# One token sum in DRAM instead of two, with the accumulating scatters one after the other

## The diff under test

The second sum in DRAM (y_dram[1]) goes, with the four stores that cleared it, its loads at the end and the four additions on GpSimd. Both kinds of block add to the one sum that is left. Ahead of each scatter GpSimd waits until the scatter of the block before, of the other u, has landed; this wait stands behind the gather of a later block and ahead of the copy of the scatter's indices. At the end VectorE waits for the load of a tile of the sum alone.

```diff
-        y_odd = Region(ring_at).take(LT_, D)
...
-        y_dram = [nc.dram_tensor(f"token_outputs_{u}", (L, D), F32, kind="Internal").ap() for u in range(2)]
+        y_dram = nc.dram_tensor("token_outputs", (L, D), F32, kind="Internal").ap()
...
             for t in range(LT_):
-                sp.dma_start(y_all[:, t], y_dram[0][t * P:(t + 1) * P, :]).then_inc(s_yl[t], 16)
-                sp.dma_start(y_odd[:, t], y_dram[1][t * P:(t + 1) * P, :]).then_inc(s_yl[t], 16)
+                sp.dma_start(y_all[:, t], y_dram[t * P:(t + 1) * P, :]).then_inc(s_yl[t], 16)
...
-            for t in range(LT_):
-                pool.dma_start(y_dram[1][t * P:(t + 1) * P, :], xg[:, 0]).then_inc(s_yz, 16)
...
-            pool.wait_ge(s_yz, 16 * LT_)
...
                         gather_rows(u).then_inc(s_xg[u], 16)
 
                         pool.wait_ge(s_sca[u], i * 16)
+                        pool.wait_ge(s_sca[1 - u], i * 16 + 16 * u)
                         nc.gpsimd.tensor_copy(idx_s[:, u], tokens[:, bass.ds(i + steps_n * u, 1)]).then_inc(s_pi, 1)
                         pool.wait_ge(s_pi, i * 4 + 2 * u + 6)
                         pool.wait_ge(s_yea, i * 2 + u + 1)
...
                         nc.gpsimd.indirect_dma_start(
-                            out=y_dram[u], out_offset=bass.IndirectOffsetOnAxis(ap=idx_s[:, u], axis=0),
+                            out=y_dram, out_offset=bass.IndirectOffsetOnAxis(ap=idx_s[:, u], axis=0),
                             in_=yo[:, u], in_offset=None, bounds_check=L - 1,
                             oob_is_err=False, compute_op=ALU.add).then_inc(s_sca[u], 16)
...
-            for t in range(LT_):
-                pool.wait_ge(s_yl[t], 32)
-                nc.gpsimd.tensor_tensor(y_all[:, t], y_all[:, t], y_odd[:, t], ALU.add).then_inc(s_ysum, 1)
...
             for t in range(LT_):
                 act.wait_ge(s_shx, 2 * t + 2)
-                act.dma_start(y_dram[0][t * P:(t + 1) * P, :], y_all[:, t]).then_inc(s_yst, 16)
+                act.dma_start(y_dram[t * P:(t + 1) * P, :], y_all[:, t]).then_inc(s_yst, 16)
...
                 if t < LT_:
-                    dve.wait_ge(s_ysum, t + 1)
+                    dve.wait_ge(s_yl[t], 16)
                     link(V.tensor_tensor(y_all[:, t], y_all[:, t], rows[:, 3], ALU.mult))
```

More of the change, by code:

```diff
@@ L424, in build @@
         s_yst = sem("token_sums_started")
-        s_yz = sem("odd_token_sums_cleared")
-        s_ysum = sem("token_outputs_summed")
         s_h2t = sem("h2_turned")
```

## The program it belongs to

```python
def expert_block(acc, blk):
    tok, wt, e = blk
    y = swiglu(xf[tok], e_gate[e], e_up[e], e_down[e])
    return acc.at[tok].add(y * wt[:, None]), None

out, _ = lax.scan(expert_block, jnp.zeros_like(xf),
                  (row_tok.reshape(nb, EXPERT_BLOCK), row_w.reshape(nb, EXPERT_BLOCK), block_e))
...
return (routed + shared).reshape(b, l, d)
...
x = x + mod[:, 5] * moe(modulate(rmsnorm(x, norm2_g[i]), mod[:, 3], mod[:, 4]), p)
return rmsnorm(x, final_g)
```

## Where the time went without the edit

| | before |
|---|---|
| time, median of three runs | 1846.08 us |
| the profiled execution: its time, its span | 1840.95 us, 1839.1 us |
| TensorE busy | 1678.5 us, 91% |
| VectorE busy | 936.0 us, 51% |
| GpSimd busy | 466.6 us, 25% |
| TensorE busy from 1200 to 1400 us | 198.69 us |
| DMA share from 1200 to 1400 us | 0.89 |
| scatters: first and last start | 1199.1 us, 1800.4 us |
| first load of a sum at the end | 1805.52 us |

### One profiled run, no edit

The page is one execution under the profiler, slowest core; times in us unless marked ns, Lnnn a source line. Parts: engine busy times, 40 slices in busy tenths (PEclk is TensorE's granted clock), DMA queues, the critical chain, the costliest instruction groups (busy, mean ns, idle before and its releaser), DMA issues.

```text
span 1839.1 us, 19726 instructions
## 1 busy us (share of the span) xinstructions
PE 1678.5 (91%) x6369; PEld 1100.6 (60%) x6369; DVE 936.0 (51%) x1119; ACT 580.4 (32%) x708; POOL 466.6 (25%) x380
## 2 busy tenths in 40 slices
PE   7999899798999999998999888499999999999990
PEld 3545666453445788756644774376767666767660
DVE  1121255833222666535433454367777767776665
ACT  3332113222121111112100120355555555555552
POOL 0000044600011343210001103335343354343543
PEclk9999999898999999999999989799999999999995
DMA  7101102003111000006543402488999998879874
GB/s 306 73 23 46 46 0 92 0 2 121 69 75 75 6 12 12 1 23 263 196 178 137 185 35 74 186 279 302 316 339 330 325 346 283 271 259 335 292 269 148
DMA packets 53463, 291.10 MB, mean 158 GB/s; under 512 B 16714, under 2 KB 19762, under 8 KB 30888
## 3 DMA queue, kind: packets, MB, share of 16 engines
q1 hardware_dynamic: 31224, 257.98, 37.1%
q0 software_dynamic: 19296, 28.28, 6.3%
q10 hardware_dynamic: 2896, 4.20, 0.7%
HBM read 289.53 MB, written 39.96 MB: 179 GB/s over the span
## 4 chain that ended last, share of the span: by engine, by line
PE 38%; DMA 8%; DVE 6%; issue 3%; ACT 2%; POOL 2%; ACTq 0%; DVEq 0%; SPq 0%; POOLq 0%
PE ps L989 7%; DMA arena<-in_w_gu 7%; PE ps L1154 6%; PE ps L1133 4%; PE ps L1135 4%; PE ps L1134 4%; PE ps L1572 3%; PE ps L986 3%; PE ps L1124 2%; POOL slot_table L1352 1%; DVE weight_parts_high L1143 1%; PE ps L1586 1%; PE ps L870 1%; ACT weight_parts_high L1140 1%; PE ps L954 1%
## 5 line engine op out<-in xcount | busy, mean ns | idle before, releaser
L550 PE MATMUL ps<-arena 128*128 128x512 f32 (+1 forms) x736 | 296.7, 560 | 1.9 <-ACTq L513 1.9
L550 PEld LDWEIGHTS ps<-arena 128*128 128x128 f32 x736 | 140.7, 195 | 142.6 <-issue 136.8
L1154 PE MATMUL ps<-arena 128*128 128x512 f32 x480 | 215.9, 592 | 0.0
L1143 DVE TENSOR_TENSOR weight_parts_low<-arena,weight_parts_low 128x2048 fp32r<-128x2048 f32 x62 | 142.1, 2292 | 116.7 <-ACT weight_parts_low L1140 116.7
L1140 ACT CAST weight_parts_low<-arena 128x2048 fp32r<-128x2048 f32 x62 | 118.3, 1908 | 256.4 <-DMA arena<-in_w_gu 130.7
L1143 DVE TENSOR_TENSOR weight_parts_high<-arena,weight_parts_high 128x2048 fp32r<-128x2048 f32 x62 | 141.9, 2289 | 22.8 <-ACT weight_parts_high L1140 22.6
L989 PE MATMUL ps<-arena 128*128 128x512 f32 x352 | 152.7, 592 | 0.0
L622 DVE SCALAR_TENSOR_TENSOR arena<-ps,arena 128x511 f32<-128x511 f32 (+1 forms) x46 | 31.8, 691 | 229.3 <-ACT arena L594 229.3
L1399 POOL DMA_INDIRECT token_outputs<-arena x60 | 95.8, 1597 | 185.7 <-DVE arena L2068 175.3
L1154 PEld LDWEIGHTS ps<-arena 128*128 128x128 f32 x480 | 86.5, 190 | 86.1 <-issue 86.1
L870 PE MATMUL ps<-arena 128*128 128x256 f32 x512 | 120.0, 395 | 9.1 <-DVE arena L907 9.1
(11 more groups left out here) (278 smaller groups left out, 2688.7 us busy)
## 6 DMA issues: line engine op xcount, KB each, us to landing
arena<-in_w_gu SPq DMA_DIRECT2D x53, 2048.0 KB, 11.2
arena<-in_w_down SPq DMA_DIRECT2D x52, 1024.0 KB, 7.0
arena<-in_w_in SPq DMA_DIRECT2D x30, 1024.0 KB, 4.8
arena<-in_ada SPq DMA_DIRECT2D x24, 1024.0 KB, 4.9
arena<-in_w_hy_out SPq DMA_DIRECT2D x4, 1024.0 KB, 4.8
arena<-in_w_ssm_out SPq DMA_DIRECT2D x4, 1024.0 KB, 4.8
arena<-in_w_o SPq DMA_DIRECT2D x4, 1024.0 KB, 4.8
arena<-token_outputs SPq DMA_DIRECT2D x8, 512.0 KB, 7.5
```

Source lines behind the costliest of these rows:

```text
L550: mm = nc.tensor.matmul(bank(g % 4)[:, 0:n], ring[:, item % RING, k, c * P:(c + 1) * P], hT[:, k, t0:t0 + n], start=(k == 0), stop=(k == K ...
L1143: return nc.vector.tensor_tensor(w_parts[half][:, 1], gu_w[:, u, half * (KD // 2):(half + 1) * (KD // 2), :], w_parts[half][:, 0].bitcast( ...
L1154: mm = nc.tensor.matmul(bank(5 + half), hhT[:, u, f, :], down_w[:, u, f, half * 512:(half + 1) * 512], start=(f == 0), stop=(f == 1))
```

## Expected

TensorE was taken to bound the loop at 10.19 us per block, with the new scatter chain slower at about 11.1 us. 1846 + 31 (loop) - 9 (ending) = 1868 us, range 1836 to 1896 us.

## Timing with the edit

Slower: a run takes 1.6% more time than it did.

The changed kernel takes 1873.74 us (median of four runs, 1861.79 to 1875.42) against 1843.68 us before (median of four, 1838.51 to 1847.09): a ratio of 1.0155 with a 95% interval of 1.0112 to 1.0199. It is 30 us slower. Of the kernels further down, the one with the wait moved down had one run of four, at 1863.07 us, that lies 2% above the other three at a lower granted clock and is left out of its ratio.

What follows compares the result with a forecast made beforehand.

Steps and rivals of the forecast that it cites:

- The link: Scatter chain on GpSimd: 10.0 us landing plus 1.1 us to the next scatter, about 11.1 us against TensorE's 10.19 us.
- another phase against the weight loads: Expert loop: with less transfer company in a slower loop, later scatters give back a third to a half of 0.9 us.
- The loop: Expert loop, 59 steps: up to 0.9 us lateness per block, some 25 to 35 us slower after the give-back.
- the second output buffer: Expert loop: its 5 to 6 us absorb growing lateness before ScalarE and then TensorE wait for landings.
- uncorrected 47 us: Expert loop's cost before any give-back: 59 x 0.9 - 6 = 47 us.
- How it reaches TensorE: Expert loop: once the second output buffer's 5 to 6 us are used up, ScalarE and then TensorE wait for landings.
- The ending: After the loop: 2.4 us of order, three times 2 us of slowing, about 1 us from half the loads: 9 us gained.
- The other side: Scatters land a good microsecond sooner, chain keeps up, only the ending's gain stays: 1837 us; faster by over 0.5% had 0.21.

## Afterwards

### Why the prediction was right

It forecast 1868 us with a range of 1836 to 1896; 1873.74 was measured. The cause is as forecast: the new wait makes the scatters one chain. A link of it is a landing (from a scatter's start until it has landed) and a hand-over (from there to the next scatter's start), and at 11.04 us (9.26 and 1.78, mean of the 56 links that waited) it is longer than the 10.0 to 10.2 us that a block took before. The wait alone, added to the kernel before, cost 34 us (1878.24 us against 1843.94). With the wait moved behind the index copy, which took the hand-over to about 1.0 us and left the landing at 9.3 us, the changed kernel came to 1826.73 us. With two fills put behind the wait, so that the hand-over was 1.38 us again on average and the landing 9.84 us, it was back at 1862.06 us.

- The link. It was forecast as 10.0 us of landing and 1.1 us of hand-over, 11.1 us. The sum held by luck, as two errors cancelled. The landing was shorter, 9.26 us. The hand-over was mis-sized: 1.78 us on average and not 1.14. The pair of rows it was taken from runs from the start of a 0.28 us copy to the start of the DMA behind it; it has neither the time from the landing to the copy nor the copies that VectorE's operation stretches, 17 of 59 in the changed kernel.
- Why the landing shrank. The forecast put it down to a slower loop and another phase against the weight loads. The slower loop is not the reason: with the wait moved down the loop took 597.6 us, less than before, at the same DMA share of 0.87, and the landing was still 9.1 us at the median. It was 10.0 and 10.4 us in the two kernels without the wait and 8.6 to 9.3 us in all five with it, so what shortens it comes with the scatters standing apart. Whether the phase has a part in it no run isolates.
- The loop. 25 to 35 us were forecast, and it grew by 40.1 us. The landings did give something back, and the longer hand-over took it again. The forecast's 6 us for the second output buffer stand in its uncorrected 47 us but not in its 25 to 35: a half to two thirds of 59 x 0.9 us is 27 to 35 us, and with the 6 us taken off it would be 21 to 29. To leave them out was right. The buffer lets TensorE run ahead, but the last scatter starts only when all links are through, and 56 of the 59 waited, the first among them.
- How it reaches TensorE. The forecast had ScalarE run out of output buffers and TensorE wait behind it. ScalarE did wait, 156.0 us in 49 waits. But the waits that TensorE itself shows are for gathers (25.3 us, 15 times), which GpSimd issues only behind the waiting scatter, and after the longest of them TensorE ran at half clock for some 6 us. This was missing. Over the loop TensorE was idle 27 us longer and busy 13 us longer for the same matmuls. With the gather issued ahead of the waiting scatter the loop fell by 28.5 us, though 55 of the 59 scatters still waited for the one before.
- The ending. 9 us were forecast; the time from the last scatter to the end fell by 9.3 us in the trace, and by 9.9 us with the ending changed alone.
- The start. The first scatter came 3.7 us later, which no term had. It does not come with the wait or the single sum: in the kernels with the wait alone and with the wait moved down it came at 1198.9 and 1197.7 us, against 1199.1 before. Its cause stays open.
- The other side. The prediction's way to a gain was landings shorter by a microsecond, so that the chain keeps up, and 1837 us. The landings did come about a microsecond sooner at the median (9.0 us against 10.0), but at the measured hand-over of 1.78 us the chain did not keep up. With the wait behind the index copy, a hand-over of about 1.0 us, it did, and the same single sum took 1826.73 us, 17 us less than the kernel before.

That an accumulating transfer has to wait for an earlier one on the same bytes is what the Trainium skill says, in DMA: Bandwidth & Descriptors, section Rules for kernel authors: the destination is read first and written later, and another write that lands in between is lost. No run here shows it, since no kernel with one sum left the wait out.

### What to carry to other kernels

When a change puts transfers one behind the other, compare landing plus hand-over with the time of a step. Count the hand-over from the landing to the next start in a row of the very instructions that will stand there, the disturbed ones too, since a few tenths of a microsecond decide once the sum is near the step. Everything that does not need the landing (index copies, waits for data) belongs ahead of that wait, and work of the same queue that others need should not stand behind it: here the first was worth 47 us and the second 23 us on the changed kernel, each by itself.

### What the runs showed of the hardware

- A GpSimd copy of 128x1 took 0.18 us undisturbed and up to 2.29 us in this place beside VectorE's 128x2048 subtraction, which reads two operands from SBUF; all 17 copies over 0.5 us ended 0.04 to 0.05 us behind the subtraction beside them. The Trainium skill, SBUF — State Buffer, section SBUF: two separate sides, has the two engines share one pair of ports under an exclusive lock that is held for a whole instruction. By that rule the copy waits for the subtraction's end, and the trace agrees.
- An accumulating scatter of 128 rows of 4 KB took 4.5 to 12.8 us to land, 9.0 at the median, while the weights streamed beside it. The next one could follow a landing by 0.99 us with all else done before. The median landing was 10.0 and 10.4 us where two scatters may be in flight and 8.6 to 9.3 us where one waits for the other, at DMA shares of 0.81 to 0.87 in the loop.
- After an idle time of 3.93 us TensorE's granted clock fell to 0.50, and it was back at 1.00 some 6 us after work had begun again: eight transposes took 1.97 us instead of 1.03 and eight matmuls of 128x512 5.63 us instead of 3.60. The stall cost 3 us more than its own length.
- Two fills of 0.52 us between a wait and an indirect DMA lengthened the way from landing to start by 0.4 us only on average, from 1.0 to 1.38 us.
